# Delta rule's tail with head pairs side by side: products of 128 moving columns, and outputs normed by token tile

**Profiler page.** How to read it: one execution, slowest core, us unless ns; L and a number is a source line. 1 busy time by engine, 2 the same in 40 slices (tenths; PEclk the granted TensorE clock), 3 DMA queues, 4 the chain that set the end, 5 groups by cost and what they waited for, 6 DMA issues and landing times.

```text
span 2268.0 us, 33371 instructions
## 1 busy us (share of the span) xinstructions
PE 2207.9 (97%) x12388; PEld 1862.2 (82%) x12388; DVE 1621.7 (72%) x2101; ACT 1161.0 (51%) x1720; POOL 364.9 (16%) x177
## 2 busy tenths in 40 slices
PE   7999999999999999999999999999988998999999
PEld 6888898878888888888988788788887987887777
DVE  5776676688767767766766798677687635658997
ACT  4445465575454444445555654444455515447875
POOL 1541000000025513511000000144202300000000
PEclk9999999999999999999999999999989877999999
DMA  9765644344667658756543345587542005559996
GB/s 307 232 229 165 206 146 135 118 149 140 203 213 238 227 170 262 231 185 204 158 141 122 120 158 186 169 262 237 185 145 76 3 6 164 188 189 320 360 360 220
DMA packets 320169, 426.92 MB, mean 188 GB/s; under 512 B 28192, under 2 KB 220080, under 8 KB 320032
## 3 DMA queue, kind: packets, MB, share of 16 engines
q1 hardware_dynamic: 315904, 412.45, 56.0%
q0 software_dynamic: 4016, 12.63, 2.1%
q10 hardware_dynamic: 112, 0.04, 0.0%
HBM read 423.97 MB, written 1.05 MB: 187 GB/s over the span
## 4 chain that ended last, share of the span: by engine, by line
PE 89%; DVE 6%; issue 1%; ACT 1%; DMA 1%; DVEq 1%; POOL 1%; SPq 0%; POOLq 0%; ACTq 0%
PE ps L281 20%; PE ps L283 20%; PE ps L282 20%; PE ps L644 10%; PE ps L3670 4%; DVE lo L256 1%; DVE room L1369 1%; PE ps L1284 1%; PE ps L630 1%; PE ps L331 1%; POOL lo L270 1%; PE ps L1126 1%; PE ps L2597 1%; PE ps L2581 1%; PE ps L2591 0%
## 5 line engine op out<-in xcount | busy, mean ns | idle before, releaser
L256 DVE TENSOR_TENSOR lo<-raw,hi 128x1024 fp32r<-128x1024 f32 (+1 forms) x727 | 1003.2, 1399 | 361.9 <-ACT hi L252 353.8
L252 ACT CAST hi<-raw 128x1024 fp32r<-128x1024 f32 (+1 forms) x737 | 766.2, 1048 | 581.2 <-PE ps L283 437.8
L281 PE MATMUL ps<-hi,xT_hi 128*128 128x512 f32 x1392 | 555.0, 399 | 5.9 <-issue 4.4
L283 PE MATMUL ps<-hi,xT_lo 128*128 128x512 f32 x1392 | 543.3, 390 | 0.0
L282 PE MATMUL ps<-lo,xT_hi 128*128 128x512 f32 x1392 | 542.5, 390 | 0.0
L281 PEld LDWEIGHTS ps<-hi,xT_hi 128*128 128x128 f32 x1392 | 262.8, 189 | 58.1 <-issue 6.0
L283 PEld LDWEIGHTS ps<-hi,xT_lo 128*128 128x128 f32 x1392 | 262.5, 189 | 56.0
L282 PEld LDWEIGHTS ps<-lo,xT_hi 128*128 128x128 f32 x1392 | 263.0, 189 | 50.4
L910 POOL TENSOR_SCALAR room<-room,vecs 128x1536 f32<-128x1536 f32 x28 | 133.3, 4762 | 233.7 <-DMA room<-in_w_ada 233.7
L281 PE MATMUL ps<-xT_hi,hi 128*128 128x256 f32 (+1 forms) x560 | 164.7, 294 | 0.9 <-DVE xT_lo L2350 0.9
L283 PE MATMUL ps<-xT_hi,lo 128*128 128x256 f32 (+1 forms) x560 | 159.4, 285 | 0.0
(11 more groups left out here) (546 smaller groups left out, 3156.6 us busy)
## 6 DMA issues: line engine op xcount, KB each, us to landing
raw<-in_w_mix_in SPq DMA_DIRECT2D x368, 256.0 KB, 2.9
raw<-in_ffn_w_in SPq DMA_DIRECT2D x352, 256.0 KB, 3.3
raw<-in_ffn_w_out SPq DMA_DIRECT2D x176, 256.0 KB, 2.9
raw<-in_w_gate SPq DMA_DIRECT2D x128, 256.0 KB, 4.9
raw<-in_w_up SPq DMA_DIRECT2D x128, 256.0 KB, 6.6
raw<-in_w_down SPq DMA_DIRECT2D x128, 256.0 KB, 5.5
room<-in_w_ada SPq DMA_DIRECT2D x32, 768.0 KB, 6.4
raw<-in_w_branch SPq DMA_DIRECT2D x96, 256.0 KB, 2.9
```

What stands on the lines that cost most here:

```text
L252: nc.scalar.copy(hi[c.hi_slot][:, 0:c.cols], raw[c.slot][:, 0:c.cols]).then_inc(rounded, 1)
L256: nc.vector.tensor_tensor(lo[c.slot][:, 0:c.cols], raw[c.slot][:, 0:c.cols], hi[c.hi_slot][:, 0:c.cols], ALU.subtract).then_inc(split, 1)
L281: pe.matmul(out, a[0], b[0], start=start, stop=False)
L283: return pe.matmul(out, a[1], b[0], start=False, stop=stop)
```

**Old kernel.**

| what | us |
|---|---|
| timed runs, median (lowest to highest) | 2263.89 (2263.28 to 2265.24) |
| span of the profiled execution | 2268.0 |
| TensorE busy in it | 2207.9 (97%) |
| VectorE busy | 1621.7 (72%) |
| ScalarE busy | 1161.0 (51%) |
| GpSimd busy | 364.9 (16%) |

**Task.**

```python
u = jnp.einsum('bhncs,bhnse->bhnce', t_mat, vb)
w = jnp.einsum('bhncs,bhnsd->bhncd', t_mat, kb * jnp.exp(G)[..., None])
...
def step(state, inp):
    u_n, w_n, qg_n, attn_n, kdec_n, gl_n = inp
    v_new = u_n - jnp.einsum('bhcd,bhde->bhce', w_n, state)
    o_n = (jnp.einsum('bhcd,bhde->bhce', qg_n, state)
           + jnp.einsum('bhcs,bhse->bhce', attn_n, v_new))
    state = (state * jnp.exp(gl_n)[..., None, None]
             + jnp.einsum('bhcd,bhce->bhde', kdec_n, v_new))
    return state, o_n
...
o = rms_norm(o, out_norm) * jax.nn.silu(zf)
```

**Change tried.** The second chunk's values are computed as the inverse times a residual (values less decayed keys times state), so that the decayed keys are transposed early, between levels of the inverse, in place of a product with the inverse in the tail. The state of a head pair stands as two diagonal blocks of a 128 x 128 tile, one product for both heads. Products for single heads move the 64 columns of their own head and 64 of the next, whose result the next product overwrites; the window's values do the same. Outputs are squared, normed and gated by token tile and no longer by head set. The splits of the first six chunks of the output projection's weights go from VectorE to GpSimd. In the first two layers some semaphores are merged into counted ones, with the same order of work.

```diff
             window.pe_scores(pe, 2)
-            for e in range(2):
-                self.pe_start(pe, e)
+            self.pe_start(pe)
             window.pe_scores(pe, 3)
-            for e in range(2):
-                self.pe_state(pe, e)
-            for e in range(2):
-                self.pe_values(pe, e)
+            self.pe_state(pe)
+            self.pe_out_first(pe)
+            self.pe_state_k(pe)
             window.pe_weights(pe, 0)
             window.pe_weights(pe, 1)
-            for e in range(2):
-                self.pe_out(pe, e)
-            for i in range(H2):
+            self.pe_values(pe)
+            window.pe_weights(pe, 2)
+            window.pe_weights(pe, 3)
+            window.pe_values(pe, 0)
+            window.pe_values(pe, 1)
+            self.pe_out_second(pe)
+            for i in range(2, H2):
...
+        def wide(self, n):
+            return slice(n * HD2, min((n + 2) * HD2, G2W))
+
+        def pe_turn_kg(self, pe):
             for h in range(4):
-                pe.matmul(ps[:, self.START_BANK[e], self.cols(h)], self.Tt[e][:, h, :], self.head(self.vb, 0, e, h), start=True, stop=True)
-                ins = pe.matmul(ps[:, self.WT_BANK[e], h * P:(h + 1) * P], self.both(self.kg, 1, h), self.Tt[e][:, 4 + h, :], start=True, stop=True)
+                ins = pe.transpose(ps[:, self.KGT_BANK, h * P:(h + 1) * P], self.both(self.kg, 1, h), ident)
+            ins.then_inc(self.kgT_turned, 1)
+
+        def pe_start(self, pe):
+            pe.wait_ge(self.inverse, 2)
+            for n in range(H2):
+                h, e = divmod(n, 2)
+                ins = pe.matmul(ps[:, self.START_BANK, self.wide(n)], self.Tt[e][:, h, :], self.vb[:, 0, self.wide(n)], start=True, stop=True)
             ins.then_inc(self.tail, 1)
...
+        def pe_state(self, pe):
+            pe.wait_ge(self.tail_done, self.STARTED)
             for h in range(4):
-                ins = pe.matmul(ps[:, self.VNEW_BANK[e], self.cols(h)], self.both(self.kd, 0, h), self.vn[e][:, h, :], start=True, stop=True)
+                ins = pe.matmul(ps[:, self.STATE_BANK, h * P:(h + 1) * P], self.both(self.kd, 0, h), self.both(self.vn, 0, h), start=True, stop=True)
             ins.then_inc(self.tail, 1)
...
+        def pe_out_first(self, pe):
+            for n in range(H2):
+                h, e = divmod(n, 2)
+                ins = pe.matmul(ps[:, self.FIRST_BANK, self.wide(n)], self.aT[e][:, h, :], self.vn[:, 0, self.wide(n)], start=True, stop=True)
+            ins.then_inc(self.tail, 1)
+
+        def pe_out_second(self, pe):
             for h in range(4):
-                o = ps[:, self.VNEW_BANK[e], self.cols(4 + h)]
-                pe.matmul(o, self.Tt[e][:, 4 + h, :], self.head(self.vb, 1, e, h), start=True, stop=False)
-                ins = pe.matmul(o, self.rows(self.wT, e)[:, h, :], self.rows(self.stn, e)[:, h, :], start=False, stop=True)
+                out = ps[:, self.SECOND_BANK[h // 2], :].rearrange("p (n w) -> p n w", w=P)[:, h % 2 * 2:h % 2 * 2 + 2, 0:HD2]
+                pe.matmul(out, self.qgT[:, h, :], self.st[:, h, :], start=h % 2 == 0, stop=False, skip_group_check=True)
+            pe.wait_ge(self.tail_done, self.VALUED)
+            for n in range(H2):
+                h, e = divmod(n, 2)
+                moved = self.vn[:, 1, self.wide(n)]
+                ins = pe.matmul(ps[:, self.SECOND_BANK[n // 4], n % 4 * P:n % 4 * P + moved.shape[-1]], self.aT[e][:, 4 + h, :], moved,
+                                start=False, stop=n % 4 == 3, skip_group_check=True)
             ins.then_inc(self.tail, 1)
...
+        def pe_state_k(self, pe):
+            pe.wait_ge(self.tail_done, self.STATED)
             for h in range(4):
-                pe.matmul(ps[:, self.OUT_BANK[e], self.cols(h)], self.aT[e][:, h, :], self.vn[e][:, h, :], start=True, stop=True)
-                o = ps[:, self.OUT_BANK[e], self.cols(4 + h)]
-                pe.matmul(o, self.rows(self.qgT, e)[:, h, :], self.rows(self.st, e)[:, h, :], start=True, stop=False)
-                ins = pe.matmul(o, self.aT[e][:, 4 + h, :], self.vn[e][:, 4 + h, :], start=False, stop=True)
+                ins = pe.matmul(ps[:, self.STATE_BANK, h * P:(h + 1) * P], self.kgT[:, h, :], self.st[:, h, :], start=True, stop=True)
+            ins.then_inc(self.tail, 1)
+
+        def pe_values(self, pe):
+            pe.wait_ge(self.tail_done, self.RESIDUAL)
+            for n in range(H2):
+                h, e = divmod(n, 2)
+                ins = pe.matmul(ps[:, self.START_BANK, self.wide(n)], self.Tt[e][:, 4 + h, :], self.vb[:, 1, self.wide(n)], start=True, stop=True)
             ins.then_inc(self.tail, 1)
...
+            dve.wait_ge(self.tail, self.START)
+            V.tensor_copy(self.vn[:, 0, :], ps[:, self.START_BANK, :]).then_inc(self.tail_done, 1)
             window.dve_scores(dve, 3)
...
+            dve.wait_ge(self.tail, self.STATE)
+            for r in self.halves:
+                ins = V.tensor_copy(self.st[r, :, r], view_bank(self.STATE_BANK, 4, P)[r, :, r])
+            ins.then_inc(self.tail_done, 1)
+            window.dve_peaks(dve, 1, (0,))
+            dve.wait_ge(self.tail, self.STATE_K)
+            V.tensor_tensor(self.vb[:, 1, :], self.vb[:, 1, :], ps[:, self.STATE_BANK, :], ALU.subtract).then_inc(self.tail_done, 1)
+            window.dve_peaks(dve, 1, (1,))
+            dve.wait_ge(self.tail, self.VNEW)
+            V.tensor_copy(self.vn[:, 1, :], ps[:, self.START_BANK, :]).then_inc(self.tail_done, 1)
+            self.dve_moment(dve, 0)
+            window.dve_inverse(dve, 0)
+            self.dve_finish(dve, 0)
+            window.dve_inverse(dve, 1)
+            self.dve_moment(dve, 1)
+            window.dve_out(dve, 0)
+            self.dve_finish(dve, 1)
+            window.dve_out(dve, 1)
             window.dve_branches(dve, (2, 3))
-            self.dve_finish(dve, 1)
-            out_2.split_some(dve, 4, NH)
             window.dve_branches(dve, (0, 1))
...
+            width = HD2 if h == self.GQ - 1 else 2 * HD2
+            w, v = self.wT[g][:, h, :], [room[:, at:at + width] for at in (5200 + 256 * t + (KV2 + g) * HD2 for t in range(TT))]
+            o0, o1 = (ps[:, self.OUT_BANK[g], 256 * t + h * HD2:256 * t + h * HD2 + width] for t in range(TT))
+            pe.matmul(o0, w[:, 0:P], v[0], start=True, stop=True)
+            pe.matmul(o1, w[:, P:2 * P], v[0], start=True, stop=False)
+            ins = pe.matmul(o1, w[:, 2 * P:3 * P], v[1], start=False, stop=True)
...
-        def split_some(self, dve, first, last):
-            for ch in self.chunks[first:last]:
-                split_chunk(dve, ch)
+        def split_first(self, pool):
+            for ch in self.chunks[0:NH]:
+                split_chunk_pool(pool, ch)
```

More of the change, by code:

```diff
@@ L1385, in build @@
     class Scan:
-        par, norm_par, pad, cw_turned, cw_done = sem("b_par"), sem("b_norm_par"), sem("b_pad"), sem("b_cw_turned"), sem("b_cw")
-        dt_abs, dt_log, decay_done = sem("b_dt_abs"), sem("b_dt_log"), sem("b_decay")
-        cum, cum_done, turned, xs_done, cb, cb_done = sem("b_cum"), sem("b_cum_done"), sem("b_turned"), sem("b_xs"), sem("b_cb"), sem("b_cb_done")
+        par, norm_par, pad, cw_done = sem("b_par"), sem("b_norm_par"), sem("b_pad"), sem("b_cw")
+        pe_step, dve_step, dt_log, xs_done, cb_done = (sem(f"b_{n}") for n in ("pe_step", "dve_step", "dt_log", "xs", "cb_done"))
+        CW_TURNED, DT_TURNED, CUM, TURNED, CB, PE_STEPS = 1, 2, 3, 4, 6, 6
+        DT_ABS, DECAY, CUMS, DVE_STEPS = 1, 2, 3, 3
         spread, seg = sem("b_spread"), sem("b_seg")
         exped, weighed, out_done, finished = sem("b_exped"), sem("b_weighed"), sem("b_out"), sem("b_finished")
-        xdt_done, ready, dt_turned = sem("b_xdt"), sem("b_ready"), sem("b_dt_turned")
+        xdt_done, ready = sem("b_xdt"), sem("b_ready")
         QUADS = HB // 4
@@ L1420, in nth, with after_pe, after_dve @@
             return self.l * self.QUADS + q + 1
+        def after_pe(self, step):
+            return self.l * self.PE_STEPS + step
+        def after_dve(self, step):
+            return self.l * self.DVE_STEPS + step
         def load(self, pool):
@@ L1443, in turn_steps @@
                 ins = pe.transpose(ps[:, b.banks[1], t * HB:(t + 1) * HB], self.dtT[:, t * P:(t + 1) * P], ident[0:HB, 0:HB])
-            ins.then_inc(self.dt_turned, 1)
+            ins.then_inc(self.pe_step, 1)
         def act_steps(self, act, b):
@@ L1450, in dve_steps @@
         def dve_steps(self, dve, b):
-            dve.wait_ge(self.dt_turned, self.l + 1)
+            dve.wait_ge(self.pe_step, self.after_pe(self.DT_TURNED))
             nc.vector.tensor_copy(dt_raw, ps[:, b.banks[1], 0:TT * HB].rearrange("p (t h) -> p t h", t=TT)).then_inc(evac_dve, 1)
@@ L1455, in turn_taps @@
             pe.wait_ge(self.par, (self.l + 1) * 80)
-            pe.transpose(ps[:, bank, 0:self.N_PAR], self.raw, ident[0:self.N_PAR, 0:self.N_PAR]).then_inc(self.cw_turned, 1)
```

(156 more changed lines are left out.)

22 lines of the change are left out of this document (5 added, 17 removed).

**After the run.** New time over old: 0.9887, so faster.

The changed kernel takes 2240.72 us (median of four runs, 2238.90 to 2242.62) where the kernel before takes 2264.56 us in the same series: a ratio of 0.9887, interval 0.9876 to 0.9899, some 24 us or 1.1% less. The span of its profiled execution is 2239.6 us.

What follows compares the result with a forecast made beforehand. The prediction took TensorE, slow at a low clock in the tail, as the bound. Some 21 us in place of 43, plus 1.4 us saved in the projection, gave 2243 us, range 2237 to 2256 us.

Steps and rivals of the forecast that it cites:

- its terms, 21 and 1.4 us: Tail and window values: first output product starts about 21 us earlier; projection products still at the low clock save another 1.4 us.
- Bound by TensorE at a low clock: Delta rule's tail: TensorE busy almost without a gap, slow rather than idle, at granted clock 0.50 from 1806.45 us.
- That wide products keep the clock up: Tail and window values: pairing heads is nearly free, about 0.22 us per wide product, and fills columns left empty before.
- the alternation of weight rows: Tail: products of 64 and 128 weight rows in turn cost 0.62 us at the low clock; the change removes an alternation.
- Fewer products: Tail and window values: 68 products in place of 88, 68 x 0.22 = 15.0 us at the high clock.
- The handovers: Tail: handovers to VectorE cost 2 to 3 us of the some 21 us expected at the high clock.
- Four more transposes within the inverse: Inverse: the four added transposes cost 0.4 us.
- The projection: Output projection: the few products still at the low clock save another 1.4 us.
- The splits' move to GpSimd: Splits going from VectorE to GpSimd: said to lie mostly off the path; no size given.
- The way to a slower kernel: Tail: state, residual, value chain drops the clock at once, low through 48 projection products, adding some 7 us: 2270 us; slower 0.03.
- the old place: Tail: if the clock falls there all the same, remaining 46 or so products cost 0.43 us each; gain about 9 us, 2255 us.

**Why the forecast held, and which step of it did not.**

Forecast were 2243 us, some 21 us less, because the tail would run at the high clock (its terms, 21 and 1.4 us, add up to 22.4); measured were 2240.72 us against 2264.56, a ratio of 0.9887 (0.9876 to 0.9899). The main cause is that products with 64 weight rows no longer alternate with products of 128. With that one part put into the kernel before (the state in blocks padded with zeros to 128 rows; same order, same 88 products, same 64 moving columns) the kernel took 2244.6 us, ratio 0.9906 (0.989 to 0.9923): by these ratios 0.94 of the 1.13% that the whole change gave, some five sixths (between three fifths and all of it, by the intervals). The forecast named the high clock but not this cause. That the change also took the alternation out is what made it come true, and in that it was luck.

- **Bound by TensorE at a low clock: right.** Before, TensorE was busy nearly without a gap from the tail's first product to the first output product, 46.7 us at a mean granted clock of 0.59. After the change it is 22.5 us at 1.00.

- **That wide products keep the clock up: wrong, and this is the step that failed.** The only ground that the forecast hinted at for the high clock was that pairing heads fills the columns that the engine left empty before its clock fell. With all single-head products and the window's values narrow again, 64 columns, the changed kernel took 2241.0 us, ratio 0.989 (0.9873 to 0.9906), at a clock of 1.00 throughout: the products start 0.22 us apart whether they move 64 or 128 columns. With wide products in the old order, the clock fell at the same step as before; it only rose earlier, among the window's values, and the kernel took 2260.09 us, ratio 0.9972 (0.9962 to 0.9983).

- **What stood in its place: the alternation of weight rows.** The forecast had it as a price (0.62 us against 0.43 at the low clock), not as the cause of the clock. At the high clock, too, a pair of one 64-row and one 128-row product took 0.72 us in the kernel before, and two of 128 rows 0.44 us when padded: 0.28 us for each 64-row product, 16 x 0.28 = 4.5 us in all. The Trainium skill says in "TensorEngine Tiling (Array Packing)", section "Key Properties", that changing the tiling mode drains TensorE. The trace fits that, with 0.36 us per product in place of 0.22, but shows no drain as such. 64-row products next to each other don't pay it: the window's scores took 0.21 us each, and the stretch of 64-row weights ahead of the tail ran at 1.00. The larger part is the clock. It fell to 0.50 at 1806.45 us, amid that alternation, while the profile shows TensorE busy 2.15 of the 2.18 us since the alternation began. The Trainium skill's "TensorE: Matmul & The Clock Gate", section "HAM oscillation — how this bites in real kernels", names idle gaps of TensorE as what lets its clock fall. Here the profile shows it fall without one between products. But the profile models where a product ends, so idle time within one would not show. By what path the alternation lowers the clock stays open. With the padded state 46.7 us become 26.8; less the 4.5 us of the price at the high clock, about 15 us of these 19.9 were the low clock (an estimate from the two traces). The reverse holds too: eight 64-row products put back into the changed kernel's second outputs took it to 2249.72 us, ratio 0.9928 (0.9911 to 0.9945); the stretch grew from 2.6 to 6.2 us, and behind it the clock stood at 0.50.

- **Fewer products: right, and rightly priced.** 20 products fewer at 0.22 us are 4.4 us. The padded kernel needs 26.8 us from the tail's first product to the first output product, the changed one 22.5: 4.3 us.

- **The handovers: oversized.** 2 to 3 us were put down for one chain of state, residual and value. In the trace one step of that chain ends last, the residual's subtraction on VectorE, 0.7 us; transposes of window weights fill it but for 0.1 us, and scores and first outputs fill the others. First product to last value took 19.4 us where the forecast's terms gave some 21. Four more transposes within the inverse were put at 0.4 us and took 0.59.

- **The projection: right.** Its first half begins at the high clock and takes 11.4 us in place of 12.9, which is the 1.4 us that had been forecast.

- **The splits' move to GpSimd: undersized.** They were called mostly off the path. With the padded state in the kernel before they still were, at the high clock and on VectorE: TensorE waited 0.9 us for the window's outputs, as in the changed kernel. In the changed kernel's tail, 4.3 us shorter again, back on VectorE, they keep TensorE waiting 4.0 us for the window's outputs, the clock falls in that wait, and the kernel takes 2245.44 us, ratio 0.9911 (0.9895 to 0.9928). The medians differ by 4.7 us, but the interval just touches that of the whole change. In the traces it is 3.5 us ahead of the first output product and 2.5 us within the projection's first half; the two spans differ by 4.0 only, and where the other 2 us come back was not followed.

- **The way to a slower kernel**, in which the new chain of handovers lets the clock fall early and stay low, did not come about: the clock was 1.00 in every stretch of the tail. Nor did it fall at the old place, for which 2255 us had been put down.

**What to carry to other kernels.**

A stream of products that the profile shows busy without a gap can still lose the high clock: look at the granted clock by stretch and at the weight rows of neighbouring products, and where a 64-row operand stands between operands of 128, try padding it with zeros to 128 rows before anything is restructured. Change one thing of a bundle at a time before the credit is given: the width, which names this change, was worth nothing in the changed kernel and 0.3% in the kernel before, and the row count, which came along with the block layout, was worth some five sixths. When a bound stage gets twice as fast, work on other engines that cost nothing before has to be looked at again.

**What was not expected of the hardware.**

- Among products of 128 weight rows, a float32 product took 0.22 us at the high clock with 64 and with 128 moving columns alike, and 0.43 us at the low clock in both forms (the window's values before, and in the widened kernel before). Only in alternation with 64 rows did the width cost: 0.42 us in place of 0.36.
- To the clock, the width made a difference only once it was low. In the kernel before, the window's values with 64 columns ran at 0.50 from 1827.30 to 1840.80 us, to their end. With 128 columns, in the same order, the clock rose among them at 1830.2 us, and in the changed kernel with the eight 64-row products at about 1817 us. What in the wide products does that was not tried.
- The step from the high to the low clock needs no wait that the profile shows: with wide products in the old order it came between two products of one unbroken sequence, whose time went from 0.42 to 0.72 us.
